# A fused two-block kernel: the first two units of the MLP multiply x before its norm is known

## The chip, the cores and the metric

The kernel runs on one core of a Trainium2 chip. The time is the device time of one launch in microseconds (us), as the median of several runs. The core has five instruction streams that run side by side and meet at semaphores: TensorE (PE, matrix products; PEld is its loading of weights), VectorE (DVE), ScalarE (ACT), GpSimd (POOL) and SyncE (SP, which issues DMA transfers). A second stream of TensorE's instructions, the loads of weights, overlaps the products.

## The reference, cut to what matters

The program is a first block (convolution, gated recurrence, attention, merged and projected by `w_out`, then an MLP) and a second block with two layers. The change lies at the seam of `w_out` and the MLP of the first block, with S = 512 positions and D = 1024 features:

```python
sh1, sc1, g1, sh2, sc2, g2 = split(c_act @ mod_w + mod_b, 6)
...
x = x + g1 * (merged @ w_out)
h2 = rms_norm(x, norm2_g) * (1.0 + sc2) + sh2
x = x + g2 * (square(relu(h2 @ mlp_w1)) @ mlp_w2)     # mlp_w1 is 1024 x 4096
```

Here `rms_norm(x, g) = x * rt * g`, where `rt = 1 / sqrt(mean(x*x) + eps)` is one number for each position. `g`, `sc2` and `sh2` have one number for each feature.

## The kernel before

x is kept turned, features on the partitions: `xres` is 8 tiles of 128 features by 512 positions. Everything is float32. TensorE multiplies in a form with fewer bits (fp32r), so each operand is kept as a rounded part and the remainder (`_hi`, `_lo`), and `mm3` (L665) makes one product of three: lo weights by hi data, hi weights by lo data, hi by hi (L667, L668, L669 in the profile). Scaled by position and by feature, `rt * scale2 * x + shift` is split into `b_hi` and `b_lo`, the operand of the MLP.

**Weights.** They come in units of 128 x 1024, in the order in which they are used: SyncE loads a unit into `raw` (a ring), ScalarE rounds it to `w_hi` (`tick`, L1390, which first waits until TensorE is done with the unit that held the slot), GpSimd subtracts (`low`, four instructions a unit, L616) and gives `w_lo`, TensorE multiplies. One unit makes one tile of 128 x 512 outputs of an up product: 8 feature tiles by three products, 24 instructions.

**The MLP.** The 4096 hidden features are handled in 16 chunks of 256. The first three (`MLP_PLAIN`) are plain: two up units, relu and square on ScalarE (`sgate`, then `a_hi`), the low part on VectorE (`hidden_ready`; L2725 and L2730), and two down units that make eight tiles, which VectorE adds onto `xres` (L2676). The order on TensorE is up 0, up 1, down 0, up 2, down 1; down 2 belongs to the next part. The other 13 chunks are "fast": they multiply half tiles by a scheme with fewer products. It needs four "turns", sums and differences of quarters of the operand: VectorE adds `b_hi + b_lo` again (`whole_x`, L2746, twice) and makes four differences (L2736 to L2742), ScalarE rounds them (`round_turns`, L1838), GpSimd gives the low parts (`low_turns`, L638). The GpSimd rows from `arena` to `w_lo` are weights of the fast part, F0 the first of them. Its first chunk reads the half tiles of `b_hi` and the first fast weights.

**The seam.** TensorE finishes the eight tiles of `w_out`; beside them VectorE adds each to `xres`, ScalarE squares it, VectorE sums the squares. `x_stats` (L779) then sums over the partitions by two products with ones (L785 for all but the last tile's squares, L787 for the last). ScalarE makes `rt` by a logarithm and an exponential (`inverse_rms`, L1436). VectorE's `norm` (L2326) goes tile by tile: `x * scale2 * rt` (L2329), ScalarE rounds with the shift added (L1455), VectorE subtracts (L2347). `project_fresh` (L706) multiplies up 0's two units together, one feature tile at a time, as they come.

**What sets the order.** Each engine runs its instructions in the order in which the code writes them; there is no planner. GpSimd's order of weights and turns is given by the stops in L646: turns 0 and 1 come ahead of the last four units, turns 3 after the last of them. VectorE's order is that of its block: turns 0, a hidden part, turns 1, the adds of down 0 with the first two steps of turns 2 among them, the rest of turns 2, the next hidden part, turns 3, then the adds of down 1, between which stand the sums for the fast weights (`first_sums`; the first of them waits for GpSimd's turns 2).

## Time and profile before

| | |
|---|---|
| Time, median of 3 runs | 3319.62 us (3319.14 to 3320.69) |
| The profiled execution: its own time | 3321.22 us |
| The profiled execution: span, mean granted clock | 3319.5 us, 0.998 |
| Busy: PE, DVE, POOL, ACT | 99%, 69%, 66%, 46% |
| Seam: last product of `w_out` starts / first product of the MLP | 572.17 / 579.15 us |
| First product of the fast part | 641.20 us |

The shares are means over the whole program; the stretch that the change touches is from about 566 to 645 us, 2% of the span. Start times are in us from the span's start. A number in brackets at the end of a timeline row is how long the engine was idle before it, and who ended that. The granted clock is 1.00 at the upper of TensorE's two levels (2.4 GHz) and 0.50 at the lower (1.2 GHz).

### The profile page before, as it was taken

How to read it: one execution, taken by the hardware profiler on the slowest of the kernel's cores; microseconds unless marked ns; L12 is line 12 of the kernel's file. 1: busy time of each engine (PE TensorE's matmuls, PEld its weight loads, DVE VectorE, ACT ScalarE, POOL GpSimd, SP SyncE). 2: the span in 40 equal slices, each digit the busy share in tenths (PEclk: the TensorE clock that was granted, in tenths of full speed). 3: DMA queues.
4: the chain of work that ended last, by engine and by line, in shares of the span. 5: the costliest groups of instructions: out<-in, count | busy, mean ns of one | idle time of the engine just before them, and what ended most of it. 6: DMA issues, size and time to landing. Idle time of an engine off the chain costs nothing.

```text
span 3319.5 us, 54199 instructions
## 1 busy us (share of the span) xinstructions
PE 3297.8 (99%) x18210; PEld 2814.1 (85%) x18210; DVE 2280.8 (69%) x3512; ACT 1515.3 (46%) x2100; POOL 2195.0 (66%) x2139
## 2 busy tenths in 40 slices
PE   9999999999999999999999999999999999999999
PEld 5888777899989997788888899889987888888998
DVE  8887685888878778715435877788878334248886
ACT  4365664433443335725534333433347545533333
POOL 6443445777768886653456888688876544468886
PEclk9999999999999999999999999999999999999999
DMA  6221453322232323332223323232223222223232
GB/s 225 87 70 64 165 184 108 111 101 101 82 114 89 114 76 108 102 122 69 70 89 109 106 100 113 76 115 108 95 89 114 89 102 70 83 95 108 102 109 99
DMA packets 94487, 343.38 MB, mean 103 GB/s; under 512 B 10609, under 2 KB 11249, under 8 KB 93954
## 3 DMA queue, kind: packets, MB, share of 16 engines
q1 hardware_dynamic: 86978, 312.11, 27.2%
q10 hardware_dynamic: 7360, 29.29, 2.7%
q8 instruction: 93, 1.52, 0.2%
q14 instruction: 56, 0.46, 0.0%
HBM read 335.03 MB, written 2.13 MB: 102 GB/s over the span
## 4 chain that ended last, share of the span: by engine, by line
PE 61%; POOL 19%; issue 15%; DVE 2%; ACT 1%; DVEq 1%; DMA 0%; POOLq 0%; ACTq 0%; SPq 0%
PE ps L667 18%; PE ps L669 18%; PE ps L668 18%; POOL w_lo L616 16%; POOL t_lo L616 1%; PE ps L1300 1%; PE ps L1282 1%; PE ps L834 1%; PE ps L835 1%; PE ps L836 1%; POOL w_lo L656 1%; PE ps L1291 1%; DVE arena L3025 1%; DVEq L3027 0%; ACT w_hi L1388 0%
## 5 line engine op out<-in xcount | busy, mean ns | idle before, releaser
L616 POOL TENSOR_TENSOR w_lo<-raw,w_hi 128x256 fp32r<-128x256 f32 (+1 forms) x1472 | 1310.5, 921 | 917.6 <-ACT w_hi L1388 915.5
L667 PE MATMUL ps<-a_hi,w_lo 128*128 128x512 f32 (+1 forms) x2720 | 1019.9, 375 | 2.7 <-issue 1.9
L669 PE MATMUL ps<-a_hi,w_hi 128*128 128x512 f32 (+1 forms) x2720 | 1006.2, 370 | 0.0
L668 PE MATMUL ps<-a_lo,w_hi 128*128 128x512 f32 (+1 forms) x2720 | 1006.0, 370 | 0.0
L616 POOL TENSOR_TENSOR w_lo<-arena,w_hi 128x512 fp32r<-128x512 f32 x514 | 774.6, 1532 | 183.4 <-ACT w_hi L1942 119.7
L667 PEld LDWEIGHTS ps<-a_hi,w_lo 128*128 128x128 f32 x2720 | 513.0, 189 | 102.9 <-issue 20.4
L669 PEld LDWEIGHTS ps<-a_hi,w_hi 128*128 128x128 f32 x2720 | 512.9, 189 | 88.4
L668 PEld LDWEIGHTS ps<-a_lo,w_hi 128*128 128x128 f32 x2720 | 513.4, 189 | 81.1 <-issue 0.5
L1388 ACT ACTIVATE w_hi<-raw 128x1024 fp32r<-128x1024 f32 x322 | 337.6, 1053 | 331.0 <-PE ps L669 312.9
L667 PE MATMUL ps<-b_hi,w_lo 128*128 128x512 f32 (+1 forms) x1036 | 389.6, 376 | 5.3 <-DVE b_lo L2347 4.0
L1942 ACT ACTIVATE w_hi<-arena 128x1024 fp32r<-128x1024 f32 x192 | 203.7, 1061 | 411.1 <-PE ps L669 411.1
L668 PE MATMUL ps<-b_lo,w_hi 128*128 128x512 f32 (+1 forms) x1036 | 387.7, 374 | 0.0
L669 PE MATMUL ps<-b_hi,w_hi 128*128 128x512 f32 (+1 forms) x1036 | 387.6, 374 | 0.0
L669 PE MATMUL ps<-t_hi,w_hi 128*128 128x256 f32 x1232 | 346.2, 281 | 0.0
L667 PE MATMUL ps<-t_hi,w_lo 128*128 128x256 f32 x1232 | 345.7, 281 | 0.4
L668 PE MATMUL ps<-t_lo,w_hi 128*128 128x256 f32 x1232 | 342.7, 278 | 0.0
L667 PEld LDWEIGHTS ps<-b_hi,w_lo 128*128 128x128 f32 x1036 | 195.7, 189 | 44.0 <-issue 8.5
L667 PEld LDWEIGHTS ps<-t_hi,w_lo 128*128 128x128 f32 x1232 | 231.9, 188 | 1.2 <-POOL w_lo L616 1.2
L668 PEld LDWEIGHTS ps<-t_lo,w_hi 128*128 128x128 f32 x1232 | 231.9, 188 | 0.0
L669 PEld LDWEIGHTS ps<-t_hi,w_hi 128*128 128x128 f32 x1232 | 231.2, 188 | 0.0
L669 PEld LDWEIGHTS ps<-b_hi,w_hi 128*128 128x128 f32 x1036 | 195.6, 189 | 35.1
L668 PEld LDWEIGHTS ps<-b_lo,w_hi 128*128 128x128 f32 x1036 | 195.8, 189 | 34.4
(345 smaller groups left out, 4950.5 us busy)
## 6 DMA issues: line engine op xcount, KB each, us to landing
raw<-in_stream SPq DMA_DIRECT2D x419, 512.0 KB, 3.3
arena<-in_stream SPq DMA_DIRECT2D x148, 512.0 KB, 3.3
arena<-in_mod_w ACTq DMA_DIRECT2D x32, 512.0 KB, 4.1
arena<-in_mod_w SPq DMA_DIRECT2D x16, 512.0 KB, 11.7
arena<-arena ACTq DMA_DIRECT2D x16, 256.0 KB, 3.7
arena<-cum_rows ACTq DMA_DIRECT2D x2, 2048.0 KB, 8.8
xres<-in_x_t SPq DMA_DIRECT2D x4, 512.0 KB, 5.3
arena<-in_first SPq DMA_DIRECT2D x8, 256.0 KB, 11.9
```

The lines of the kernel that those rows point to most:

```text
L616: last = pool.tensor_tensor(to[:, at], of[:, at], hi[:, at].bitcast(F32), ALU.subtract)
L656: pool.tensor_tensor(w_lo[:, s, 0:S], of, w_hi[:, s, 0:S].bitcast(F32), ALU.subtract).then_inc(fast_lo, 1)
L667: pe.matmul(out, lo, x_hi, start=start, stop=False)
L668: pe.matmul(out, hi, x_lo, start=False, stop=False)
L669: return pe.matmul(out, hi, x_hi, start=False, stop=stop)
L834: pe.matmul(out, a_hi[:, f, tok], w_lo[:, s, w], start=f == 0, stop=False)
L835: pe.matmul(out, a_lo[:, f, tok], w_hi[:, s, w], start=False, stop=False)
L836: last = pe.matmul(out, a_hi[:, f, tok], w_hi[:, s, w], start=False, stop=f == KT - 1)
L1282: pe.matmul(ps[:, 4 + c.sc.n % 2, w], q_h[g % 2][:, i, r * P:r * P + P], k_h[g % 2][:, i, w], start=True, stop=True).then_inc(scores_done, 1)
L1291: last = pe.transpose(ps[:, 6, j * P:j * P + P], probs[:, c.turn.n % 2, j * P:j * P + P], ident[:, :])
L1388: act.activation(w_hi[:, slot, :], raw[:, slot, :], ACT.Copy).then_inc(hi_ready, 1)
L1942: act.activation(w_hi[:, slot, :], fast_units(c.part.n)[j], ACT.Copy).then_inc(fast_hi, 1)
```

## The change

Chunk 0's two up units no longer multiply the normalised operand. Beside `w_out`, ScalarE rounds `x * scale2` (`raw_hi`) and VectorE gives the low part (`raw_low`), tile by tile as they are added; the statistics' last sum is split into high and low parts too, as the second block does it. `project_raw(0)` and `(1)` multiply these. After each unit a shift product (`shift_product`) multiplies the same weights by the shift: 16 products with 2 moving columns into a column of the accumulator. `split_stats`, two products, stands between the two raw units in place of `x_stats`. VectorE's `scale_raw` multiplies a raw tile by `rt` and adds up the shift's column; ScalarE's `raw_relu` does relu with that column as bias, and the square. The norm then writes `b_hi` and `b_lo` over the raw ones, each tile once raw unit 1 has read it (`raw_read`), and `project_fresh` is now chunk 1's up product. Turns 0 and 1 are made among the adds of down 0 (`first_turns`), turns 2 and 3 after the next hidden part; ScalarE rounds the turns later; GpSimd's stops change; two more accumulator tiles are counted, and the fast part of the MLP begins at another bank.

```diff
-                for stop, k in zip((end - 5, end - 2, end - 1, end) if part else (end - 5, end - 4, end - 2, end), range(4)):
+                for stop, k in zip((end - 5, end - 2, end - 1, end) if part else (end - 3, end - 2, end, end), range(4)):
...
-            x_stats()
+            def shift_product(s, n):
+                if n == 1:
+                    pe.wait_ge(rt_ready, c.rt.at(0))
+                out = ps[:, 6 + n, 0:2]
+                for k in range(KT):
+                    w = slice(k * P, k * P + P)
+                    pe.matmul(out, w_lo[:, s, w], shift_split[:, k, :], start=k == 0, stop=False)
+                    last = pe.matmul(out, w_hi[:, s, w], shift_split[:, k, :], start=False, stop=k == KT - 1)
+                return last
+            def project_raw(n):
+                bank, s = bank_v(), unit()
+                for k in range(KT):
+                    if n == 0:
+                        pe.wait_ge(op_ready, c.op.at(k + 1))
+                    w = slice(k * P, k * P + P)
+                    last = mm3(ps[:, bank, :], w_hi[:, s, w], w_lo[:, s, w], b_hi[:, k, :], b_lo[:, k, :], k == 0, k == KT - 1)
+                    if n == 1:
+                        last.then_inc(raw_read, 1)
+                tile(shift_product(s, n))
...
+            project_raw(0)
+            split_stats()
+            project_raw(1)
+            c.op.n += KT
             project_fresh(bank_a(), bank_a(), of=OF_B)
             for chunk in range(1, MLP_PLAIN):
-                mlp_up()
+                if chunk > 1:
+                    mlp_up()
                 down((chunk - 1) % 2)
...
+                def round_tile(k):
+                    act.wait_ge(raw_read, k + 1)
+                    round_tiles(dst, [k], shift)
+                def raw_relu(m):
+                    act.wait_ge(raw_scaled, m + 1)
+                    act.activation(sgate[:, m, :], sgate[:, m, :], ACT.Relu, bias=shift_bias[:, m:m + 1])
+                    act.drain()
+                    relu_square(0, m)
+                round_tile(0)
+                round_tile(1)
+                raw_relu(0)
+                for k in range(2, 5):
+                    round_tile(k)
+                raw_relu(1)
+                pass_v()
+                tick()
+                for k in range(5, KT):
+                    round_tile(k)
...
+            def scale_raw(m):
+                y = v_tile()
+                dve.tensor_copy(shift_bias[:, m:m + 1], ps[:, 6 + m, 0:1])
+                dve.tensor_tensor(sgate[:, m, :], y, rt, ALU.mult).then_inc(dve_evacuated, 1)
+                dve.drain()
+                dve.tensor_tensor(shift_bias[:, m:m + 1], shift_bias[:, m:m + 1], ps[:, 6 + m, 1:2], ALU.add).then_inc(raw_scaled, 1)
+            scale_raw(0)
+            norm(b_hi, b_lo, scale2, shift, lambda k: scale_raw(1) if k == 4 else None)
...
-            mlp_turns(0)
-            mlp_up(0)
-            mlp_turns(1)
+            mlp_up(0, False)
+            def first_turns(n):
+                k, n = n // 4, n % 4
+                if n < 2:
+                    whole_x(k, n)
+                else:
+                    turn_step(k, 2 * n - 4)
+                    turn_step(k, 2 * n - 3)
             dve.drain()
             c.tiles.n += 2
-            add_tiles(mlp_out, beside=lambda n: whole_x(2, n - 3) if n in (3, 4) else None)
-            turn_sums(2)
+            add_tiles(mlp_out, beside=first_turns)
             mlp_up(1, True)
+            mlp_turns(2)
             mlp_turns(3)
```

On VectorE at the seam, the rows before are the last add of `w_out` and the start of the norm:

```order
L2676 SCALAR_TENSOR_TENSOR xres<-ps,cols,xres 128x512
L2329 SCALAR_TENSOR_TENSOR arena<-xres,cols,arena 128x512 x2
L2347 SCALAR_TENSOR_TENSOR b_lo<-arena,cols,b_hi 128x512
L2329 SCALAR_TENSOR_TENSOR arena<-xres,cols,arena 128x512
L2347 SCALAR_TENSOR_TENSOR b_lo<-arena,cols,b_hi 128x512
L2329 SCALAR_TENSOR_TENSOR arena<-xres,cols,arena 128x512
```

And now, from the last step of the split statistics (L2343) on, with `scale_raw` (L2768 to L2771), the norm's product (L2382) and its low part (L2400):

```order
L2343 TENSOR_TENSOR sq_split<-arena,sq_split 128x512
L2768 COPY cols<-ps 128x1
L2769 TENSOR_TENSOR sgate<-ps,arena 128x512
L2771 TENSOR_TENSOR cols<-cols,ps 128x1
L2382 SCALAR_TENSOR_TENSOR arena<-xres,cols,arena 128x512 x2
L2400 SCALAR_TENSOR_TENSOR b_lo<-arena,cols,b_hi 128x512
L2382 SCALAR_TENSOR_TENSOR arena<-xres,cols,arena 128x512
L2400 SCALAR_TENSOR_TENSOR b_lo<-arena,cols,b_hi 128x512
L2382 SCALAR_TENSOR_TENSOR arena<-xres,cols,arena 128x512
L2400 SCALAR_TENSOR_TENSOR b_lo<-arena,cols,b_hi 128x512
L2382 SCALAR_TENSOR_TENSOR arena<-xres,cols,arena 128x512
L2400 SCALAR_TENSOR_TENSOR b_lo<-arena,cols,b_hi 128x512
```

A raw tile's scaling comes ahead of the norm, and a second one stands before its fifth low part.

On VectorE after the norm, the rows before are turns 0 (L2746 and L2736 to L2742), chunk 0's hidden part (L2725, L2730) and the start of turns 1:

```order
L2746 TENSOR_TENSOR arena<-b_hi,b_lo 128x512 x2
L2736 TENSOR_TENSOR arena<-arena 128x256
L2738 TENSOR_TENSOR arena<-arena 128x256
L2740 TENSOR_TENSOR arena<-arena 128x256
L2742 TENSOR_TENSOR arena<-arena 128x256
L2725 TENSOR_TENSOR arena<-sgate 128x512
L2730 TENSOR_TENSOR a_lo<-arena,a_hi 128x512
L2725 TENSOR_TENSOR arena<-sgate 128x512
L2730 TENSOR_TENSOR a_lo<-arena,a_hi 128x512
L2746 TENSOR_TENSOR arena<-b_hi,b_lo 128x512 x2
L2736 TENSOR_TENSOR arena<-arena 128x256
```

Now they are the hidden part (L2793, L2798) and the adds of down 0 (L2729), among which turns 0 (L2820, L2805 and on) begin:

```order
L2793 TENSOR_TENSOR arena<-sgate 128x512
L2798 TENSOR_TENSOR a_lo<-arena,a_hi 128x512
L2793 TENSOR_TENSOR arena<-sgate 128x512
L2798 TENSOR_TENSOR a_lo<-arena,a_hi 128x512
L2729 SCALAR_TENSOR_TENSOR xres<-ps,cols,xres 128x512
L2820 TENSOR_TENSOR arena<-b_hi,b_lo 128x512
L2729 SCALAR_TENSOR_TENSOR xres<-ps,cols,xres 128x512
L2820 TENSOR_TENSOR arena<-b_hi,b_lo 128x512
L2729 SCALAR_TENSOR_TENSOR xres<-ps,cols,xres 128x512
L2805 TENSOR_TENSOR arena<-arena 128x256
L2807 TENSOR_TENSOR arena<-arena 128x256
L2729 SCALAR_TENSOR_TENSOR xres<-ps,cols,xres 128x512
```

The hidden part moved ahead of the turns, and the turns among the adds.

On GpSimd, the rows before from chunk 1's first up unit to the fast part (each x4 is one unit or one turn):

```order
L616 TENSOR_TENSOR t_lo<-arena,t_hi 128x256 x4
L616 TENSOR_TENSOR w_lo<-raw,w_hi 128x256 x4
L616 TENSOR_TENSOR t_lo<-arena,t_hi 128x256 x4
L616 TENSOR_TENSOR w_lo<-raw,w_hi 128x256 x8
L616 TENSOR_TENSOR t_lo<-arena,t_hi 128x256 x4
L616 TENSOR_TENSOR w_lo<-raw,w_hi 128x256 x8
L616 TENSOR_TENSOR t_lo<-arena,t_hi 128x256 x4
```

And now, from the same unit on:

```order
L618 TENSOR_TENSOR w_lo<-raw,w_hi 128x256 x8
L618 TENSOR_TENSOR t_lo<-arena,t_hi 128x256 x4
L618 TENSOR_TENSOR w_lo<-raw,w_hi 128x256 x4
L618 TENSOR_TENSOR t_lo<-arena,t_hi 128x256 x4
L618 TENSOR_TENSOR w_lo<-raw,w_hi 128x256 x8
L618 TENSOR_TENSOR t_lo<-arena,t_hi 128x256 x8
```

Turns 0 moved behind two more units and turns 2 behind the last unit, next to turns 3.

## Rows read from the trace of the kernel before

**Rows 1.** Windows: stretch, length; busy PE, PEld, DVE, ACT, POOL (x count); clock, DMA, GB/s.

```profile
572.40:579.15 6.75, 2.15 (x6) 0.52 (x4) 3.06 (x5) 3.39 (x5) 0.00 (x0) 0.90 0.23 78
579.15:584.40 5.25, 5.25 (x12) 4.09 (x13) 4.97 (x8) 2.17 (x4) 0.00 (x0) 0.50 0.02 3
641.20:900.00 258.80, 258.80 (x1656) 236.08 (x1655) 214.56 (x281) 103.08 (x136) 199.78 (x137) 1.00 0.28 97
```

**Rows 2.** Timeline: start, length, engine, line, operation; last w_out product to first MLP product.

```profile
572.17 0.40 PE L669 MATMUL ps<-a_hi,w_hi 128*128 128x512 f32 x1
572.40 1.02 PE L785 MATMUL ps<-arena,ones 128*128 128x512 f32 x2
574.07 1.12 PE L787 MATMUL ps<-arena,ones 128*128 128x512 f32 x2 [0.65 <-ACT arena L1462]
...
576.65 1.59 DVE L2329 SCALAR_TENSOR_TENSOR arena<-xres,cols,arena 128x512 f32<-128x512 f32 x2 [3.30 <-ACT arena L1443]
...
579.15 0.76 PE L667 MATMUL ps<-b_hi,w_lo 128*128 128x512 f32 x1 [3.95 <-DVE b_lo L2347]
```

**Rows 3.** TensorE in the timeline: last plain units and first fast products.

```profile
628.60 0.47 PE L667 MATMUL ps<-a_hi,w_lo 128*128 128x512 f32 x1 [1.90 <-issue]
...
632.26 0.45 PE L667 MATMUL ps<-a_hi,w_lo 128*128 128x512 f32 x1
...
638.48 0.39 PE L667 MATMUL ps<-a_hi,w_lo 128*128 128x512 f32 x1
...
640.97 0.39 PE L669 MATMUL ps<-a_hi,w_hi 128*128 128x512 f32 x1
641.20 0.28 PE L667 MATMUL ps<-b_hi,w_lo 128*128 128x256 f32 x1
```

**Rows 4.** VectorE in the timeline, from the norm to the fast part.

```profile
588.17 0.75 DVE L2347 SCALAR_TENSOR_TENSOR b_lo<-arena,cols,b_hi 128x512 fp32r<-128x512 f32 x1
...
593.90 0.68 DVE L2725 TENSOR_TENSOR arena<-sgate 128x512 f32<-128x512 f32 x1
...
605.97 0.75 DVE L2676 SCALAR_TENSOR_TENSOR xres<-ps,cols,xres 128x512 f32<-128x512 f32 x1 [2.04 <-PE ps L669]
...
619.25 0.68 DVE L2725 TENSOR_TENSOR arena<-sgate 128x512 f32<-128x512 f32 x1
...
622.92 2.37 DVE L2746 TENSOR_TENSOR arena<-b_hi,b_lo 128x512 f32<-128x512 f32 x2
...
627.99 0.79 DVE L2742 TENSOR_TENSOR arena<-arena 128x256 f32<-128x256 f32 x1
631.22 0.75 DVE L2676 SCALAR_TENSOR_TENSOR xres<-ps,cols,xres 128x512 f32<-128x512 f32 x1 [2.44 <-PE ps L669]
...
636.84 0.74 DVE L2676 SCALAR_TENSOR_TENSOR xres<-ps,cols,xres 128x512 f32<-128x512 f32 x1
```

**Rows 5.** GpSimd in the timeline, end of the plain part.

```profile
624.70 6.74 POOL L616 TENSOR_TENSOR w_lo<-raw,w_hi 128x256 fp32r<-128x256 f32 x8
631.40 3.26 POOL L616 TENSOR_TENSOR t_lo<-arena,t_hi 128x256 fp32r<-128x256 f32 x4
634.62 6.39 POOL L616 TENSOR_TENSOR w_lo<-arena,w_hi 128x512 fp32r<-128x512 f32 x4
```

**Rows 6.** ScalarE in the timeline, the last rounding of turns.

```profile
628.96 1.04 ACT L1838 ACTIVATE t_hi<-arena 128x1024 fp32r<-128x1024 f32 x1
```

**Rows 7.** VectorE durations by line: minimum, median and maximum in ns.

```profile
L2725 DVE TENSOR_TENSOR arena<-sgate x6: 681/954/1790, 593.9 to 644.4; 128x512 f32<-128x512 f32 x6
L2676 DVE SCALAR_TENSOR_TENSOR xres<-ps,cols,xres x136: 733/740/752, 545.7 to 925.5; 128x512 f32<-128x512 f32 x136
```

**Rows 8.** TensorE in the timeline, eight products with 128 columns.

```profile
206.97 1.05 PE L926 MATMUL ps<-arena 128*128 128x128 f32 x8
207.86 0.61 PE L928 MATMUL ps<-arena 128*128 128x128 f32 x4
```

**Rows 9.** VectorE in the timeline, two products of PSUM and the root.

```profile
1286.10 1.30 DVE L2317 TENSOR_TENSOR ps<-ps,arena 128x512 f32<-128x512 f32 x2 [2.58 <-ACT arena L1443]
```

More of the change, by code:

```diff
@@ L1749, in final_project @@
                     pass_v()
-                    if m >= 2:
-                        act.wait_ge(dve_evacuated, c.dve.at(-2))
-                        x_square(m - 2)
-            def norm(dst, shift):
-                logs()
-                for k in range(KT - 2, KT):
-                    act.wait_ge(dve_evacuated, c.dve.at(k + 1 - KT))
-                    x_square(k)
-                c.sq.n += 2
-                inverse_rms(D)
-                round_tiles(dst, range(KT), shift)
+                    if m:
+                        raw_hi(scale2[:, m - 1:m], m - 1, m + 1)
+                        x_square(m - 1)
+                raw_hi(scale2[:, KT - 1:KT], KT - 1, KT)
+                x_square(KT - 1)
+                tick()
+            def norm(dst, shift):
+                c.split.n += 1
+                c.sq.n += 1
+                inverse_rms(D, sign=-1.0)
+                pass_v()
+                tick()
+                def round_tile(k):
[12 more added lines that the diff above has]
+                raw_relu(1)
+                pass_v()
+                tick()
+                for k in range(5, KT):
+                    round_tile(k)
+                c.hid.n += 2
             def raw_rms():
@@ L1819, in down, with mlp_up @@
                     pass_v(4)
-            def relu_square(half, m):
-                act.activation(a_hi[:, 2 * half + m, :], sgate[:, m, :], ACT.Square).then_inc(relu_squared, 1)
-            def mlp_up(half, beside=lambda m: None):
+            def mlp_up(half, beside=lambda m: None, ticked=False):
                 for m in range(2):
-                    tick()
+                    if m or not ticked:
+                        tick()
                     beside(m)
@@ L2701, in add_raw @@
                 split_sum()
-            c.sq.n += 3 * HG_HEADS + CT + 2
-            add_tiles([(m, modp[:, 2 * KT + m:2 * KT + m + 1]) for m in range(KT)], True)
+            c.sq.n += 3 * HG_HEADS + CT
+            shift = modp[:, 3 * KT:4 * KT]
+            dve.tensor_copy(shift_split[:, :, 0:1].rearrange("p k n -> p (k n)"), shift)
             dve.drain()
+            dve.tensor_tensor(shift_split[:, :, 1:2].rearrange("p k n -> p (k n)"), shift,
+                              shift_split[:, :, 0:1].rearrange("p k n -> p (k n)").bitcast(F32), ALU.subtract)
+            add_raw([(m, modp[:, 2 * KT + m:2 * KT + m + 1]) for m in range(KT)], lambda m: scale2[:, m:m + 1], True)
             take_rt()
-            norm(b_hi, b_lo, scale2, modp[:, 3 * KT:4 * KT])
+            def scale_raw(m):
[6 more added lines that the diff above has]
+            norm(b_hi, b_lo, scale2, shift, lambda k: scale_raw(1) if k == 4 else None)
+            dve.memset(cols[:, 126:127], 0.0).then_inc(normalised, 1)
             def hidden(part, m, t):
@@ L3243, in _ @@
                 c.dve.widen()
-                add_raw([(m, 1.0) for m in range(KT)], "ffn2_g", True)
+                add_raw([(m, 1.0) for m in range(KT)], lambda m: par(PAR2, "ffn2_g", m), True)
                 c.dve.ring = WIDE
```

70 lines of the change are left out of this document (39 added, 31 removed).

## The prediction

> **What bounds the kernel now.** I read the windows first, to see where TensorE, busy 99% of the span, is not at full use. The fast part after 641.20 is solid: 258.80 us busy in a stretch of 258.80, clock 1.00 [rows 1]. Before it lie two holes. From 572.40 to 579.15 TensorE does 2.15 us of work, the statistics, and waits for the rest; then twelve products take 5.25 us at a granted clock of 0.50, the lower of its levels [rows 1], against 11 steps from 638.48 to 640.97 at the upper one, 0.227 us each [rows 3]. The second hole is smaller: 1.90 us idle before 628.60, then nine products to 632.26 in 3.66 us where 2.04 would do [rows 3]. So the holes cost 6.75 + (5.25 - 2.72) + 1.90 + 1.62 = 12.8 us of TensorE's time, 1.0 of them two fp32 statistics products that would be needed in some form.
>
> The timeline of the seam shows what the first hole waits for: the last square, the statistics for the last tile (574.07 to 575.19), logarithm and exponential on ScalarE, the first norm step at 576.65, its low part, the first product at 579.15 [rows 2]. Then I read VectorE and GpSimd, since the fast part needs the turns from them. VectorE runs from the norm's end (588.17 + 0.75 = 588.92) nearly without pause to 605, waits up to 2.04 us between the adds of down 0, and ends turns 3 at 627.99 + 0.79 = 628.78 [rows 4]. ScalarE rounds them at once [rows 6], GpSimd comes to them at 631.40, after two units of 3.37 us each, and to the first fast weights, F0, at 634.62; one of their two units in that row is 3.2 us, so F0 is ready at 637.8 [rows 5]. TensorE takes F0 at 641.20 and waits for nothing: the two engines have some 3.4 us in hand there. Since nothing in the fast part waits, I take whatever moves 641.20 as moving the end by as much.
>
> **The change on TensorE.** Removed: the holes above. Added: shift products, 2 x 16 instructions with 2 moving columns. No row shows so few columns. The nearest are eight products with 128 columns, which follow each other at (207.86 - 206.97) / 8 = 0.111 us [rows 8]; they also load weights for each. I take 0.111, 1.8 us for each unit; the bounds are 0.06 (half of it, as if the load were partly hidden) and 0.227, the full 512-column step [rows 3]. The two split statistics products are 0.45 us. If TensorE alone decided, the 240 products from the seam to the fast part, 32 shift products and 0.45 would end at 572.40 + 54.4 + 3.6 + 0.45 = 630.9, a gain of 10.3 us. That is the ceiling; it needs the turns and F0 by 631, and they are what the change makes late.
>
> **The change on VectorE, step by step.** Raw unit 0 ends at 572.40 + 24 x 0.227 = 577.8, its shift at 579.6, the statistics at 580.1. From the statistics' end to the first norm step were 576.65 - 575.19 = 1.46 us [rows 2], so the root is there at 581.6, 4.9 later than before. The raw operand itself costs nothing: rounding, low part and sums stand beside the 5.4 us of each `w_out` tile, where VectorE had only one add and one sum; at the last tile some 2 us of cover remain before unit 0's last feature tile needs it, and if that cover were gone unit 0 would wait at most 1 us.
>
> - `scale_raw(0)`: the product of the accumulator and the root is 1.30 / 2 = 0.65 us [rows 9]; with two column steps and a pause 1.0 (bounds 0.65 and 1.5). To 582.6.
> - The norm: 588.92 - 576.65 = 12.3 us before [rows 2, 4]. To 594.9. The second `scale_raw` inside it: 1.0. ScalarE's two relus and squares and one rounding of weights between its norm rounds: 0.9 (from 0, if VectorE's own two steps hide them, to 2). To 596.8.
> - Stretch. The norm of before ran while GpSimd was idle (0.00 us busy in both early stretches [rows 1]) and each step took 0.75 [rows 4]. Now GpSimd lowers chunk 1's second unit and down 0's first unit, together some 7 us, during it. VectorE's steps with two operands in SBUF stretch beside GpSimd: L2725 takes from 0.68 to 1.79, 0.95 in the median; L2676, with one operand in the accumulator, stays between 0.733 and 0.752 [rows 7]. Seven of the norm's 16 steps by 0.4: 2.8 us (0 to 6). To 599.6.
> - Chunk 0's hidden part, four steps of 0.68 [rows 4] and pauses: 3.1, to 602.7. TensorE, at the norm's pace in `project_fresh`, ends chunk 1's up units about 602, so down 0 waits 1 us for the hidden part.
> - First down tile: six products and the way to VectorE, 1.7, to 604.4. Then eight adds of 0.75 [rows 4] with turns 0 and 1 among them. One set of turns beside GpSimd takes 628.78 - 622.92 = 5.86 [rows 4]; I take 5.7. 6.0 + 11.4 gives 621.8. The waits between adds that stood there before (2.04 and smaller ones) are filled: that is what this part of the change earns.
> - The second hidden part: 622.92 - 619.25 = 3.7 before [rows 4]; all of it beside GpSimd now, 4.2, to 626.0. Turns 2 and 3: 2 x 5.86, to 637.7, against 628.78 before: 8.9 us later.
>
> **From the turns to the fast part.** ScalarE rounds in 1.04 [rows 6], to 638.8; GpSimd needs 3.26 for turns 3 and 3.2 for F0 [rows 5]. Its own line (two late units, then turns 2 behind them) is free at about 639, so 0.3 more: F0 is ready at 645.6. Before, GpSimd stood ready 3.4 us too early; of the 8.9 that much is absorbed, and the shorter queue in front of turns 3 gives another 1. A second path ends at the same time: the adds of down 1 come behind turns 3 on VectorE, the first at 637.7 in place of 631.22, and with the sums between them they step by (636.84 - 631.22) / 3 = 1.87 [rows 4]. The fourth frees TensorE's last accumulator at 637.7 + 0.75 + 0.3 + 5.6 = 644.4, and one tile more, 1.5, ends at 645.9. TensorE will wait 3 to 4 us before down 1 (GpSimd's late unit) and again some 4 us between its tiles.
>
> So the fast part starts at about 645.8, 4.6 us later. Against the profiled execution's own 3321.22 this is 3325.8; the median of the runs is 1.6 below that execution, so 3324.2. The first hole does go; what is late next is VectorE, which had no hole to lose there and gets more work.
>
> On the stretch the Trainium skill has a rule that speaks against the change (SBUF — State Buffer, "Who interferes with whom"): VectorE's second read and write port is the one that GpSimd uses, and the pair is held by one of them at a time. The trace agrees where it can show it, 0.68 against up to 1.79 for two SBUF operands and 0.733 to 0.752 with one in the accumulator [rows 7]. By the rule the norm, now beside GpSimd, stretches as summed, +4.6; by the row of the norm alone, 0.75 for each step, the sum would be +1.8.
>
> **Rivals.** *TensorE takes its gain.* VectorE's chain is overestimated: with steps at 0.68 and turns at some 3.6 in place of 5.7 it ends 13 us earlier, the turns are ready at 632 or so, and the start of the fast part is set by TensorE and GpSimd at 632 to 634: -7 to -9 us, 3311 to 3313. For it: the trace's short steps where GpSimd is idle. Against: GpSimd has the same seven units and four turns to lower, and is free of work only early. 0.10.
>
> *The waits only move.* Half the stretch is missing and the fast part begins at 639 to 643.5: within 2.5 us of before, 3317.5 to 3322. For it: the terms 2.8, 0.9 and 5.7 are estimates, all taken on the dear side of the middle. 0.22.
>
> *The clock falls before the fast part (slower).* Both holes of before were followed by a granted clock of 0.50, for 5.25 and 3.66 us, and each cost 1.6 to 2.5 [rows 1, 3]. Now the waits at down 1 total about 8 us and the last lies directly ahead of the fast part, whose start is no longer covered by slack. If the lower level runs into it, another 1.6 to 2.5, for a second such drop twice: +6.2 to +9.6, 3326 to 3329. It decides from a wait of some 2 us (1.90 was enough) within the last tiles; against it stands that the waits there are split in pieces of 0.5 to 2. 0.17.
>
> *A shift product costs a full step.* At 0.227 the root comes 1.9 later, and since everything behind it is VectorE's chain: +6.5, 3326. 0.06.
>
> The forecast itself has 0.45, with its own range of 3322 to 3327 from the bounds of its terms.
>
> **Numbers.** A measurement of this kernel tells about 0.2%, 6.6 us, from no change: below 3313.0 is faster, above 3326.3 slower. Faster: the first rival, 0.10. Slower: the clock rival, half of the shift rival and the top of the forecast's range, 0.22. The rest, 0.68, is within. The range, 3314 to 3329, leaves out most of the first rival and the far end of the third.
>
> **What would show it.** The step at `rt`: the first norm product at 581 to 582. The norm's steps near 1.2 beside GpSimd and 0.75 elsewhere, its end near 599.6. Turns 3 made at about 638. The first product of the fast part near 646, behind VectorE's adds or GpSimd's F0, with no wait of more than 0.5 us from 572 to 585. If the fast part starts before 635 the chain on VectorE was wrong; if it starts later than 649, or runs at 0.50 when it starts, the clock or a wait that I have not listed took over.

## The result

The changed kernel takes 3327.55 us in the median of 14 runs (3326.62 to 3329.19); the kernel before, run beside it, 3319.86 (3318.93 to 3321.66, 14 runs). The ratio is 1.0023 with a 95% interval of 1.0015 to 1.0030: slower, by 0.23%. The forecast was 3324.2, in a range of 3314 to 3329.

The profiled execution of the changed kernel has a span of 3325.0 us (its own time 3326.74) at a mean granted clock of 0.999. The page's shares for engines do not move; everything stands in the 80 us around the seam. First the windows, as in [rows 1]: stretch, length, busy time of PE, PEld, DVE, ACT and POOL with counts, granted clock, share of DMA, GB/s.

```profile
550.00:556.00 6.00, 3.99 (x18) 3.00 (x17) 3.98 (x5) 3.93 (x6) 6.00 (x7) 1.00 0.30 89
574.49:582.18 7.69, 7.69 (x44) 6.67 (x43) 5.34 (x7) 2.19 (x3) 3.88 (x4) 1.00 0.21 70
...
646.57:905.40 258.83, 258.83 (x1653) 236.01 (x1654) 217.83 (x283) 102.33 (x136) 202.85 (x138) 1.00 0.28 97
```

The holes of [rows 1] at the seam are gone: from the end of `w_out`'s products (574.49) through raw unit 0 and its shift to the statistics, TensorE is busy for all of 7.69 us at clock 1.00. But 2 us are missing in a stretch of which the prediction did not speak, 550 to 556. The fast part behind 646.57 is as solid as before, 258.83 of 258.83. TensorE's rows, to be read beside [rows 2, 3]:

```profile
552.61 0.47 PE L669 MATMUL ps<-a_hi,w_lo 128*128 128x512 f32 x1 [2.01 <-POOL w_lo L618]
...
579.93 0.17 PE L1071 MATMUL ps<-t_hi,w_lo 128*128 128x2 f32 x1
...
581.63 0.47 PE L802 MATMUL ps<-sq_split,neg_tri 128*128 128x512 f32 x1
...
582.18 0.40 PE L669 MATMUL ps<-b_hi,w_lo 128*128 128x512 f32 x1
...
604.37 0.50 PE L669 MATMUL ps<-a_hi,w_lo 128*128 128x512 f32 x1 [1.07 <-DVE a_lo L2798]
...
631.38 0.76 PE L669 MATMUL ps<-a_hi,w_lo 128*128 128x512 f32 x1 [3.04 <-issue]
...
646.57 0.35 PE L669 MATMUL ps<-b_hi,w_lo 128*128 128x256 f32 x1 [0.60 <-POOL w_lo L618]
```

The shift product is 16 instructions from 579.93 to 581.63, 0.106 us each (0.111 was taken). The statistics follow, and raw unit 1 (582.18) without a wait. Down 0 waits 1.07 us for VectorE's hidden part, down 1 waits 3.04, and the first product of the fast part comes at 646.57, against 641.20 in [rows 3], with 0.60 us of waiting for F0. That is 5.37 us, of the two spans' 5.5. VectorE's rows, beside [rows 4]:

```profile
574.69 0.75 DVE L2729 SCALAR_TENSOR_TENSOR xres<-ps,cols,xres 128x512 f32<-128x512 f32 x1 [2.70 <-PE ps L671]
...
583.80 0.16 DVE L2768 COPY cols<-ps 128x1 f32<-128x1 f32 x1 [3.44 <-ACT arena L1472]
...
584.72 1.89 DVE L2382 SCALAR_TENSOR_TENSOR arena<-xres,cols,arena 128x512 f32<-128x512 f32 x2
586.54 1.22 DVE L2400 SCALAR_TENSOR_TENSOR b_lo<-arena,cols,b_hi 128x512 fp32r<-128x512 f32 x1
...
592.29 0.74 DVE L2400 SCALAR_TENSOR_TENSOR b_lo<-arena,cols,b_hi 128x512 fp32r<-128x512 f32 x1
...
599.01 2.36 DVE L2400 SCALAR_TENSOR_TENSOR b_lo<-arena,cols,b_hi 128x512 fp32r<-128x512 f32 x2
...
637.40 0.80 DVE L2811 TENSOR_TENSOR arena<-arena 128x256 f32<-128x256 f32 x1
638.30 0.75 DVE L2729 SCALAR_TENSOR_TENSOR xres<-ps,cols,xres 128x512 f32<-128x512 f32 x1
```

The last add of `w_out` starts at 574.69. Before, it was 572.60:

```profile
572.60 0.75 DVE L2676 SCALAR_TENSOR_TENSOR xres<-ps,cols,xres 128x512 f32<-128x512 f32 x1 [1.87 <-PE ps L669]
```

So 2.09 us are lost ahead of the seam. From there the chain runs as it was worked out. The steps stretch: the norm's low part takes 1.22 us beside GpSimd's unit at 584.80 and 0.74 without it. Turns 3 are made at 638.20, and the adds of down 1 come behind them at 638.30. GpSimd, beside [rows 5]:

```profile
584.80 4.68 POOL L618 TENSOR_TENSOR w_lo<-raw,w_hi 128x256 fp32r<-128x256 f32 x4 [3.17 <-ACT w_hi L1417]
...
627.23 8.07 POOL L618 TENSOR_TENSOR w_lo<-raw,w_hi 128x256 fp32r<-128x256 f32 x8
635.26 3.54 POOL L618 TENSOR_TENSOR t_lo<-arena,t_hi 128x256 fp32r<-128x256 f32 x4
639.38 3.66 POOL L618 TENSOR_TENSOR t_lo<-arena,t_hi 128x256 fp32r<-128x256 f32 x4 [0.57 <-ACT t_hi L1891]
643.00 7.63 POOL L618 TENSOR_TENSOR w_lo<-arena,w_hi 128x512 fp32r<-128x512 f32 x5
```

It lowers two late units to 635.30, turns 2, waits 0.57 for turns 3, and F0 (the first weights of the fast part) begins at 643.00. The first fast product, at 646.57, comes 8.37 us after turns 3 are made and 3.57 after F0 begins.

### The profile page after: what moved, and what is told of

Same layout as the page of the kernel before. It is cut to its first block, busy times and chain, and to the rows that moved or that the text cites. A ratio compares the mean times of both kernels' runs of the same rounds, so it can differ in the third digit from the quotient of the medians.

```text
span 3325.0 us, 54299 instructions
## 1 busy us (share of the span) xinstructions
PE 3300.5 (99%) x18240; PEld 2815.9 (85%) x18240; DVE 2296.6 (69%) x3531; ACT 1519.9 (46%) x2108; POOL 2201.6 (66%) x2139
## 3 DMA queue, kind: packets, MB, share of 16 engines
HBM read 335.03 MB, written 2.13 MB: 101 GB/s over the span
## 4 chain that ended last, share of the span: by engine, by line
PE 61%; POOL 18%; issue 14%; DVE 3%; ACT 1%; DVEq 1%; DMA 0%; POOLq 0%; ACTq 0%; SPq 0%
PE ps L669 18%; PE ps L671 18%; PE ps L670 18%; POOL w_lo L618 16%; POOL t_lo L618 1%; PE ps L1329 1%; PE ps L1311 1%; PE ps L836 1%; PE ps L837 1%; PE ps L838 1%; POOL w_lo L658 1%; PE ps L1320 1%; DVE arena L3107 1%; DVEq L3109 0%; DVE arena L2382 0%
## 5 line engine op out<-in xcount | busy, mean ns | idle before, releaser
L1417 ACT ACTIVATE w_hi<-raw 128x1024 fp32r<-128x1024 f32 x322 | 337.4, 1053 | 323.2 <-PE ps L671 304.5
```

The source lines that it names most:

```text
L1417: act.activation(w_hi[:, slot, :], raw[:, slot, :], ACT.Copy).then_inc(hi_ready, 1)
```

## The experiments

Each was timed beside the kernel before, in 10 or 11 runs (two single runs excepted). The diffs are cut to the lines that matter. Since the seam starts at another moment from run to run, the last column measures from the start of VectorE's last add of `w_out` to the first product of the fast part, each from that run's own trace. From that product to the end of the span every profile has 2678.1 to 2678.5 us, before and after alike (2679.3 and 2679.9 in the two runs that start it earliest), so its start is what counts.

| kernel | median us | ratio to before (95%) | last add of `w_out` | first fast product | between |
|---|---|---|---|---|---|
| before | 3319.86 | | 572.60 | 641.20 | 68.60 |
| changed | 3327.55 | 1.0023 (1.0015 to 1.0030) | 574.69 | 646.57 | 71.88 |
| changed, unit's rounding first | 3324.48 | 1.0014 (1.0005 to 1.0023) | 572.48 | 644.42 | 71.94 |
| changed, shift product cut | 3327.05 | 1.0019 (1.0010 to 1.0028) | 576.49 | 647.13 | 70.64 |
| changed, whole x on ScalarE | 3323.82 | 1.0010 (1.0000 to 1.0019) | 576.25 | 643.57 | 67.32 |
| changed, half low parts | 3323.62 | 1.0011 (1.0002 to 1.0020) | 576.56 | 644.58 | 68.02 |
| changed, turns at their old places | 3327.30 | 1.0023 (1.0013 to 1.0032) | 574.41 | 645.51 | 71.10 |
| before, square early | 3321.14 | 1.0004 (0.9995 to 1.0013) | 573.21 | 640.09 | 66.88 |
| before, whole x on ScalarE | 3319.99 | 1.0000 (0.9991 to 1.0009) | 572.25 | 638.30 | 66.05 |
| first version | 3320.13 | 1.0000 (0.9991 to 1.0009) | 573.02 | 640.54 | 67.52 |
| second version | 3319.29 | 0.9999 (0.9990 to 1.0008) | 572.41 | 638.92 | 66.51 |
| third version | 3318.77 | 0.9998 (0.9989 to 1.0007) | 572.25 | 637.85 | 65.60 |

**The loss ahead of the seam.** Before, ScalarE rounded two of `w_out`'s weight units (L1388) before its first square (L1462), which waits until VectorE has added to x, and so for the load of x (the DMA that ends VectorE's wait):

```profile
537.85 1.06 ACT L1388 ACTIVATE w_hi<-raw 128x1024 fp32r<-128x1024 f32 x1
539.95 1.06 ACT L1388 ACTIVATE w_hi<-raw 128x1024 fp32r<-128x1024 f32 x1 [1.04 <-PE ps L669]
...
545.65 2.07 DVE L2676 SCALAR_TENSOR_TENSOR xres<-ps,cols,xres 128x512 f32<-128x512 f32 x3 [9.49 <-DMA xres<-in_x_t]
...
546.43 0.63 ACT L1462 ACTIVATE arena<-xres 128x512 f32<-128x512 f32 x1 [5.42 <-DVE xres L2676]
```

In the changed kernel the first raw rounding (L1450) waits for the same add, and the second of these units (L1417) stands behind it and the square:

```profile
546.44 0.72 ACT L1450 ACTIVATE b_hi<-xres,cols 128x512 fp32r<-128x512 f32 x1 [7.73 <-DVE xres L2729]
547.07 0.61 ACT L1491 ACTIVATE arena<-xres 128x512 f32<-128x512 f32 x1
547.59 1.05 ACT L1417 ACTIVATE w_hi<-raw 128x1024 fp32r<-128x1024 f32 x1
...
548.72 9.51 POOL L618 TENSOR_TENSOR w_lo<-raw,w_hi 128x256 fp32r<-128x256 f32 x11 [7.10 <-ACT w_hi L1417]
```

The unit that was rounded at 539.95 is now rounded at 547.59, GpSimd gets it at 548.72, and TensorE waits 2.01 us. Two runs test it. One puts the unit first again in the changed kernel:

```diff
-                    if m:
-                        raw_hi(scale2[:, m - 1:m], m - 1, m + 1)
-                        x_square(m - 1)
+                    for k in (range(0) if m < 2 else range(2) if m == 2 else range(m - 1, m)):
+                        raw_hi(scale2[:, k:k + 1], k, m + 1)
+                        x_square(k)
```

> The changed kernel with one order on ScalarE altered: the rounding of w_out's third weight unit stands ahead of the first two tiles' raw rounding and square (which wait for the load of x), as it stood before the change. Theory A (that order costs TensorE the 2.01 us wait at 552.61, on top of what happens at the seam): the wait disappears, the first product of the fast part comes 2.0 us earlier (646.57 to about 644.6), and the time falls by 2 us to about 3325.5. Rival (the wait is covered, since VectorE's and GpSimd's line from the seam to the fast part does not start with TensorE): the wait disappears, the fast part starts within 0.5 us of 646.57, and the time stays at 3327.5.

ScalarE's rows of this run:

```profile
539.84 1.06 ACT L1417 ACTIVATE w_hi<-raw 128x1024 fp32r<-128x1024 f32 x1 [1.04 <-PE ps L671]
546.57 0.72 ACT L1450 ACTIVATE b_hi<-xres,cols 128x512 fp32r<-128x512 f32 x1 [5.67 <-DVE xres L2729]
```

The wait is gone, the last add starts 2.21 us earlier, the fast part 2.15, the median falls by 3.1. Theory A (the order on ScalarE cost TensorE its wait, and the end of the program with it) held; the rest of the path did not absorb it. The seam itself stays as it is (71.94 against 71.88). Rows of the three engines in the same run show its end:

```profile
629.20 0.47 PE L669 MATMUL ps<-a_hi,w_lo 128*128 128x512 f32 x1 [3.00 <-issue]
...
635.27 0.79 DVE L2811 TENSOR_TENSOR arena<-arena 128x256 f32<-128x256 f32 x1
...
637.05 0.47 PE L669 MATMUL ps<-a_hi,w_lo 128*128 128x512 f32 x1 [2.17 <-DVE xres L2729]
...
640.83 9.36 POOL L618 TENSOR_TENSOR w_lo<-arena,w_hi 128x512 fp32r<-128x512 f32 x6
...
644.42 0.36 PE L669 MATMUL ps<-b_hi,w_lo 128*128 128x256 f32 x1
```

Turns 3 are made at 635.27 + 0.79 = 636.06, and the first fast product comes 8.36 us after them and 3.59 after F0 begins: the same steps as in the changed kernel. TensorE's wait of 2.17 for an add lies ahead of that and does not set the end.

The other run makes the loss alone, in the kernel before:

```diff
-                    if m >= 2:
-                        act.wait_ge(dve_evacuated, c.dve.at(-2))
-                        x_square(m - 2)
+                    if m:
+                        act.wait_ge(dve_evacuated, c.dve.at(-1))
+                        x_square(m - 1)
...
-                for k in range(KT - 2, KT):
+                for k in range(KT - 1, KT):
```

> The kernel before, with its squares on ScalarE one tile earlier: the first square, which waits for the load of x, then stands ahead of the rounding of w_out's third weight unit, as the raw rounding does in the changed kernel. All else is as before. Theory A: a wait of about 2 us appears on TensorE near 552.6 and moves all behind it; time +2 us, 3322. Rival (the order on ScalarE costs nothing by itself, the wait came from ScalarE's longer work for each tile): no wait, time within 0.5 us of before.

```profile
551.11 0.47 PE L667 MATMUL ps<-a_hi,w_lo 128*128 128x512 f32 x1 [0.61 <-POOL w_lo L616]
```

A wait appears, but of 0.61 us: the order alone costs that much. The unit is rounded at 546.57 there, 1.02 earlier than in the changed kernel, where the raw rounding (0.72) stands ahead of it as well; the last 0.4 I put down to GpSimd's unit, which has VectorE's raw low parts beside it; that was not tested by itself. The expected 2 us were a miss; the two causes (the order, and more work ahead of the unit) add up to it. The median is 1.2 us above that of before in the runs beside it, and the interval includes no change.

**What sets the seam.** Three runs each relieve one engine. Theory B says that VectorE's line of work from the root to turns 3 sets the start of the fast part, C that TensorE's own work does, D that GpSimd's line does as much.

The shift product cut to one feature tile of eight (the bias is then only a part of the sum):

```diff
-                for k in range(KT):
+                for k in range(1):
...
-                    last = pe.matmul(out, w_hi[:, s, w], shift_split[:, k, :], start=False, stop=k == KT - 1)
+                    last = pe.matmul(out, w_hi[:, s, w], shift_split[:, k, :], start=False, stop=True)
```

> The changed kernel with 2 of the 16 products of each shift product (the bias is a part of the sum only). Theory B (the root's arrival starts VectorE's line, which sets the start of the fast part): only the first shift product counts, the root comes 14 x 0.111 = 1.55 us earlier (583.8 to 582.2), the turns and the fast part too, time -1.5 us. Rival C (TensorE's own work sets it): both count, -3.1 us. Rival D (GpSimd's line sets it, and is started by its own units): 0 to -0.5 us.

```profile
582.31 0.47 PE L802 MATMUL ps<-sq_split,neg_tri 128*128 128x512 f32 x1 [0.30 <-DVE sq_split L2343]
```

The statistics now wait 0.30 us for VectorE's split sum of squares: it was hidden behind the first shift product and comes out at once. So the root comes only 1.13 us earlier, measured from the last add (584.47 - 576.49 = 7.98, against 583.80 - 574.69 = 9.11), and the fast part comes 1.24 earlier (70.64 against 71.88). Read in the trace, the root's arrival passes on about one to one, as theory B says, and C (3.1 us) falls. D (0 to 0.5 us) is not told apart by this run: two executions of the changed kernel differ by 0.5 themselves (71.88, and 71.40 in the repeat below), and the medians differ by 0.5 only.

Whole x written by ScalarE, eight adds off VectorE:

```diff
                     round_tiles(dst, [k], shift)
+                    act.activation(x_turns[k % 4][:, k // 4 * S:k // 4 * S + S], t, ACT.Identity, bias=shift[:, k:k + 1]).then_inc(whole_made, 1)
...
-                whole_x(k, 0)
-                whole_x(k, 1)
                 turn_sums(k)
...
```

> The changed kernel with the eight adds of whole x (L2820, 8.6 us of VectorE between 606 and 635) taken off VectorE: ScalarE writes the same values beside the norm, as shifted tile, where it rounds the tile. The turns then have only their four differences. Theory B (VectorE's line sets the start of the fast part): turns 3 are made 8 to 9 us earlier (638.2 to about 629.5) and the fast part starts 6 us or more earlier, at 640.5 or below; time -6 us or more. Rival D (GpSimd's line, which is busy for 36.3 of the 39.4 us from 606.69 on, sets it as much): it loses only its three waits for turns (3.1 us) and some of the stretch; the fast part starts at 642 to 645, time -1.5 to -4.5 us.

VectorE and GpSimd in this run:

```profile
631.00 0.81 DVE L2816 TENSOR_TENSOR arena<-arena 128x256 f32<-128x256 f32 x1
...
636.08 1.07 DVE L2864 TENSOR_TENSOR arena<-arena 128x512 f32<-128x512 f32 x1 [3.42 <-POOL t_lo L619]
```

```profile
626.23 6.89 POOL L619 TENSOR_TENSOR w_lo<-raw,w_hi 128x256 fp32r<-128x256 f32 x8
633.07 6.50 POOL L619 TENSOR_TENSOR t_lo<-arena,t_hi 128x256 fp32r<-128x256 f32 x8
```

Turns 3 are made at 631.81, relative to the last add 8.0 us earlier (55.56 against 63.51), as B expected. The fast part gains 4.6 and starts at 643.57, and the median falls by 3.7: for these it was D that expected as much (642 to 645, 1.5 to 4.5 us). VectorE's second row shows where the rest went: the first sum waits 3.42 us for GpSimd's turns 2, which come right behind two late units without a pause. So VectorE did set it, but GpSimd's line lay close behind (it waited only 0.57 us for turns 3 in the changed kernel) and takes over once VectorE is earlier.

GpSimd relieved instead, with half of the low parts of the last five units ahead of the fast part (U13 to U17) left out:

```diff
+                        d = D // 2 if ENDS[0] - 5 <= n < ENDS[0] else D
-                        low(w_lo[:, s, :], raw[:, s, :], w_hi[:, s, :]).then_inc(lo_ready, 1)
+                        low(w_lo[:, s, 0:d], raw[:, s, 0:d], w_hi[:, s, 0:d], 4 * d // D).then_inc(lo_ready, 1)
```

> The changed kernel in which GpSimd gives the low parts of the last five units ahead of the fast part (U13 to U17) for half of the weights only; the rest of w_lo is left as it was. That takes 5 x 1.7 = 8.5 us off GpSimd between 606 and 635. Theory B (VectorE's line sets the start of the fast part, GpSimd follows it): VectorE's turns 3 come only as much earlier as its steps stretch less (1 to 3 us), the rounding, the turns' low part and F0 follow behind: 646.57 falls by 1 to 3 us, time by as much. Rival D (GpSimd's line sets it as much): 4 us or more.

```profile
632.56 3.36 POOL L619 TENSOR_TENSOR t_lo<-arena,t_hi 128x256 fp32r<-128x256 f32 x4 [1.46 <-ACT t_hi L1893]
637.37 3.65 POOL L619 TENSOR_TENSOR t_lo<-arena,t_hi 128x256 fp32r<-128x256 f32 x4 [1.45 <-ACT t_hi L1893]
```

VectorE's last step of turns 3 and the first fast product:

```profile
635.42 0.79 DVE L2813 TENSOR_TENSOR arena<-arena 128x256 f32<-128x256 f32 x1
...
644.58 0.36 PE L671 MATMUL ps<-b_hi,w_lo 128*128 128x256 f32 x1
```

The fast part gains 3.9 us (68.02 against 71.88), between the theories, for 8.5 us of work. GpSimd now waits for both of the last turns (1.46 and 1.45), so VectorE leads. Turns 3 are made at 636.21, measured from the last add 3.9 us earlier than in the changed kernel (59.65 against 63.51), and the first fast product comes 8.37 after them, as there: the whole gain went through VectorE. It idles as long between the two moments as in the repeat of the changed kernel (8.9 against 8.8 us), so its steps were shorter, with less of GpSimd beside them. In all five profiles that keep the changed kernel's order from the seam on (its two, the unit's rounding first, the shift product cut, and this one) the first fast product comes 8.36 to 8.38 us after turns 3. The two engines are coupled, and the expectation for B (1 to 3) was too low because it took the stretch for the smaller part.

The same relief of VectorE in the kernel before:

```diff
-                round_tiles(dst, range(KT), shift)
+                for k in range(KT):
+                    t = tt[:, c.t.n % 2, :]
+                    round_tiles(dst, [k], shift)
+                    act.activation(x_turns[k % 4][:, k // 4 * S:k // 4 * S + S], t, ACT.Identity, bias=shift[:, k:k + 1]).then_inc(whole_made, 1)
...
```

> The kernel before, with the eight adds of whole x done by ScalarE beside the norm, as in the run that did the same to the changed kernel, and nothing else. If in the kernel before VectorE and GpSimd were some 3 us early at the fast part (what the prediction read there), taking 8 us off VectorE gives only what GpSimd's unit ahead of 628.60 waited for: the wait of 1.90 and the lower clock behind it, 0 to 3.5 us, time 3316.5 to 3320. Rival (VectorE sets the fast part's start in the kernel before too): 4 us or more.

```profile
605.41 0.75 DVE L2682 SCALAR_TENSOR_TENSOR xres<-ps,cols,xres 128x512 f32<-128x512 f32 x1 [5.51 <-PE ps L670]
```

VectorE sits idle for 5.51 us ahead of down 0's first add, and the median does not move (3319.99; the seam is 66.05 in its profile, 66.88 with the square early). There, VectorE and GpSimd were early, as the prediction read it; in the changed kernel the same edit is worth 3.7.

**The order of the turns.** The changed kernel with the turns where they stood before, on VectorE (shown), ScalarE and GpSimd:

```diff
-            mlp_up(0, False)
-            add_tiles(mlp_out, beside=first_turns)
-            mlp_up(1, True)
-            mlp_turns(2)
-            mlp_turns(3)
+            mlp_turns(0)
+            mlp_up(0, False)
+            mlp_turns(1)
+            add_tiles(mlp_out, beside=lambda n: whole_x(2, n - 3) if n in (3, 4) else None)
+            turn_sums(2)
+            mlp_up(1, True)
+            mlp_turns(3)
...
```

> The changed kernel with the turns where they were before the change, on all three engines: turns 0 right behind the norm, turns 1 behind the hidden part of chunk 0, turns 2 among and behind the adds of down 0, turns 3 behind the next hidden part; ScalarE's roundings and GpSimd's stops as before. Theory B (VectorE's line): TensorE waits some 5 us more for the hidden part ahead of down 0, the adds wait for TensorE again, and turns 3 and the fast part come 3 to 5 us later than in the changed kernel, at 650 or later; time 3330 to 3333. Rival D (GpSimd's line): GpSimd has turns 0 in its idle time of 600.8 to 606.7, and the fast part starts 2 to 3.5 us earlier, time 3324 to 3326.

```profile
608.19 0.80 PE L669 MATMUL ps<-a_hi,w_lo 128*128 128x512 f32 x1 [5.17 <-DVE a_lo L2797]
...
645.51 0.28 PE L669 MATMUL ps<-b_hi,w_lo 128*128 128x256 f32 x1
```

Both theories miss. Down 0 waits 5.17 us for the hidden part, as B said, but GpSimd and VectorE get so much from early turns (made while GpSimd idles, at 0.42 a step) that the fast part comes no later (71.10, against 71.88 and 71.40 in the two profiles of the changed kernel) and the time is the same. The clock fell behind the 5.17 us as well (0.58 from 608.19 to 614.00). The new places of the turns save TensorE a wait and cost the other two as much.

**Two single runs for the clock.** The medians differ by 7.7 us, the profiled executions by 5.5.

> The kernel before, once more, for its clock after the wait of 1.90 us ahead of down 1. In the profile of before the granted clock fell there (0.66 from 628 to 633) and the execution took 3321.22, above the median of 3319.8; in the two runs that left that stretch alone and had the lower clock nowhere behind 590 it did not. If the fall is an accident of single executions: no fall in this one, the fast part some 1.6 us earlier (639.6) and the time near 3319.6. If it belongs to the kernel: as in the first profile.

> The changed kernel, once more, for its clock after the wait of about 2 us near 552. In its first profile the clock stayed at 1.00 there and the execution (3326.74) was one of the fastest of 14; in three of the runs with the same wait it fell (0.72 to 0.77 from 550 to 556) and the seam came 1.6 to 1.9 us later. If that is what spreads the executions (3326.6 to 3329.2): the time goes with the clock of this stretch, about 3326.8 without a fall and 3328.3 with one.

The kernel before gave 3321.49 with the clock fallen again (0.66 from 628 to 633, as in its first profile): the expectation of an accident missed. Yet of the 20 runs of it beside this one, 16 are below 3320, and all of these have a mean clock of 0.999; the three at 0.998 took 3320.8 to 3321.4. Over all 100 runs of the kernel before, beside the result and the experiments, 58 are below 3320; where the clock is given, 0.998 stands only above 3320.3. Both profiled executions are of that dearer kind, 1.4 to 2.1 above the median; it is the smaller one, but not rare. The changed kernel gave 3327.62, with the clock fallen where it had not in the first profile:

```profile
550.00:556.00 6.00, 3.91 (x11) 2.83 (x10) 3.83 (x4) 3.79 (x6) 6.00 (x8) 0.72 0.27 89
```

Its last add came at 576.12, 1.43 later than in the first profile, and the fast part at 647.52, 0.95 later; the time rose by 0.9, not by the 1.5 expected. So the wait of 2 us near 552 has a second price in some executions: in the four profiles with the lower clock there the last add comes 1.4 to 1.9 us later than in the first profile of the changed kernel, 0.1 to 0.6 of it a longer wait. These are four of the six profiles of the changed order with a wait of 1.67 us or more there. By pairs, 3321.2 and 3321.5 against 3326.7 and 3327.6, the change costs some 5.8; by medians 7.7. That fits the two falls: both profiles of before have the one behind 628.60, which most of its runs by their times do not have, and most profiles of the changed order with the wait have the one near 552. That this makes up the whole difference is not shown, since the clock by stretch is seen only in profiles.

**Versions.** The first has both repairs (unit first, whole x on ScalarE); the second also rounds the units U13 and U14 ahead of the two relus of chunk 1; the third also moves the sums among the adds of down 1 by two adds.

```diff
+            tick(ahead=1)
+            tick(ahead=2)
             mlp_up(1, ticked=True)
...
-                if n == 0:
+                if n == 2:
                     dve.wait_ge(turns_ready, 3)
-                if n < 4:
-                    mlp_sum(n, 0)
+                if 2 <= n < 6:
+                    mlp_sum(n - 2, 0)
```

> The changed kernel with both the rounding of w_out's third unit first on ScalarE and whole x written by ScalarE. If the two losses are separate and add: from the last add of w_out (572.5, without the wait) the fast part starts 67.3 us later as in the second of them, at 639.8; time 6.8 to 8 us below the changed kernel, 3319.5 to 3320.7, about the kernel before. If the first was only hidden behind the second, 3323 to 3324.

> As the run before it, with ScalarE's roundings of U13 and U14 ahead of its two relus of chunk 1, which nothing needs early. Rival D (GpSimd's line binds once VectorE is relieved): GpSimd starts U13 1.2 us and U14 some 2 us earlier and the fast part starts 1 to 2 us earlier, at 638 to 639; time 3317.5 to 3319.5, under the kernel before. Theory B: no difference from the run before it.

> As the run with U13 and U14 rounded first, with VectorE's sums for the fast weights two adds later among the adds of down 1, so that the adds, for which TensorE waited 0.92 + 0.16 + 0.73 us, no longer stand behind the sum that waits for GpSimd's turns 2. Expected: these waits go, the fast part starts when GpSimd's F0 is ready, at 637.8 in place of 638.9; time 3318 to 3319. If the later sums hold up the fast weights on ScalarE and GpSimd, a wait shows inside the first fast chunk and the time stays at 3319.3.

The times are those expected (the first version's fast part came 0.7 later than expected). The two repairs add, 7.4 us against 3.1 and 3.7 alone, and the third version's first fast product waits for F0 and for nothing else:

```profile
625.04 0.47 PE L670 MATMUL ps<-a_hi,w_lo 128*128 128x512 f32 x1 [0.94 <-issue]
...
637.85 0.36 PE L670 MATMUL ps<-b_hi,w_lo 128*128 128x256 f32 x1 [1.65 <-POOL w_lo L619]
```

It is 8.8 us below the changed kernel and 0.6 below the kernel before in the runs beside it (3319.38); the interval of 0.9989 to 1.0007 does not tell that from nothing. Nor is it shown to be faster than the second: the 1.07 us by which its fast part starts earlier are gone behind it (2679.9 us to the end, against 2678.1), with a wait of 0.33 for GpSimd inside the first fast chunk.

## Why the prediction was nearly right

The result lies within the range, but 3.4 us above the forecast, outside the forecast's own 3322 to 3327 and above 3326.3, the line from which the prediction called it slower and to which it gave 0.22. The range reached that far for a rival, the clock ahead of the fast part, that did not happen as described; so that it held is in part luck. The forecast was off in three places: the chain was 1.3 us too long, 2.1 ahead of the seam were missing, and 1.6 were taken off that should have stayed. Put right, it is 3326.6, the first profiled execution (3326.74); the median is another 0.8 above it, which the lower clock near 552 may explain, but no run shows it.

- *The chain from the root to turns 3* held, step by step. Taken from the last add of `w_out` (2.09 later in the profile), the steps come out so, forecast against trace: root 581.6 / 581.7; norm's end 599.6 / 599.3; hidden part 602.7 / 602.2; first add 604.4 / 604.0; adds and turns 0 and 1 621.8 / 619.8; second hidden part 626.0 / 624.6; turns 3 637.7 / 636.1; fast part 645.8 / 644.5. Against the profile of before the seam costs 3.3 us, not 4.6. The size that was off is the 6.0 + 11.4 us for the adds and the turns among them: 15.9 in the trace; turns 1's two adds of whole x, for one, were not stretched (0.68 each in the trace).
- *"The raw operand itself costs nothing"* is the step that failed. On VectorE it holds; on ScalarE it does not. I counted the durations beside a `w_out` tile, but not what is queued behind the wait for x's load: a weight unit. It cost 2.1 us, and more in the executions in which the clock fell there. ScalarE's rows of before, read beside the new order in the code, would have shown it.
- *The step from one profile to the median* failed too. I took 1.6 us off, as if the excess of before's profiled execution belonged to every execution. It goes with the lower clock behind 628.60, which most executions of before, by their times, do not have. And the sum dates the start of the fast part from the root, not from the time of before, so nothing of before's excess was in it: the forecast should have been the sum itself, 3325.8. Most of the "3.4 us in hand" came from the same fall, as shown below.
- *The reading of TensorE* was right: the holes went, and the wait moved to down 1 (3.04 us), as said. The ceiling itself (a fast part from 630.9) no run came near; the third version starts it at 637.85.
- *The rival of the clock ahead of the fast part* fell. The clock did fall there in all five profiles with the changed order from the seam on: in two behind the wait ahead of down 1 (0.50 from 631.38 to 637.06 in the first), in three behind the next wait, of 2.03 to 2.17 us (0.57 from 637 to 641 with the unit's rounding first). Yet the first fast product came 8.36 to 8.38 after turns 3 in all of them: TensorE was back in time for F0 at either clock, so these falls cost nothing. The fall that counted was another, at 552. (The 3.66 us behind 628.60 in the profile of before ran at 0.55, not 0.50 throughout.)
- *The rival of the full step* fell: 0.106 us each. *The waits only move* (a fast part from 639 to 643.5) fell too: 646.57, or 644.5 without the 2.09 ahead of the seam. *TensorE takes its gain* (632 to 634) fell as well, and no version reached it.

Of the 3.4 us in hand: the run of before with the square early differs only ahead of the seam, and its clock stayed at 1.00 from 628 to 633. Its rows of GpSimd's F0 and TensorE's first fast product:

```profile
635.64 9.37 POOL L616 TENSOR_TENSOR w_lo<-arena,w_hi 128x512 fp32r<-128x512 f32 x6
...
640.09 0.28 PE L667 MATMUL ps<-b_hi,w_lo 128*128 128x256 f32 x1
```

These are 4.45 us apart, 0.9 more than the 3.57 to 3.59 of the changed kernel, where TensorE takes F0 as it comes; in the profile of before it is 6.58. So an execution of before without the fall has some 0.9 us in hand, and measured against it (66.88) the seam of the changed kernel costs 5.0 us. With the 2.1 ahead of the seam that is 7.1 of the 7.7 by which the medians differ.

Of the stretch: VectorE's two steps of the norm took 0.74 to 0.75 us where GpSimd was idle and up to 1.05 and 1.22 beside it. That fits the contention that the Trainium skill describes for VectorE instructions with two inputs in SBUF beside GpSimd (SBUF — State Buffer, "Who interferes with whom"). The run with half the low parts shows what it is worth: with 8.5 us less of GpSimd's work, turns 3 came 3.9 us earlier.

## What to carry to other kernels

A hole on the busiest engine is worth what the next engine's line of work leaves of it: before filling it, date the engines that feed the work behind it, and move their work first. When an operation is added on an engine that works in order, look at what stands behind it and not only at how long it takes: here a wait for x's load came to stand in front of a weight's rounding, and TensorE paid for it. And compare a forecast with the median only after asking whether the profiled execution is an ordinary one.

## What the runs showed of the hardware

Waits of about the same length on TensorE were followed by the lower clock in some executions and not in others: near 552, waits of 2.01 and 1.67 us left it at 1.00, waits of 2.09, 2.13, 2.31 and 2.59 did not; ahead of down 1 (628 to 633, where the wait stands), waits of 3.04 and 3.02 us went with 0.74 and 0.80, waits of 3.00 and 3.01 with 1.00. In the kernel before a wait of 1.90 us at this place was followed by 0.66 in both of its profiles and by 1.00 in the run with the square early. Thirty-two products with two moving columns, each with its own weights, ran at 0.106 us each, the pace of those with 128 columns (0.111).
